# Weights loaded two units at a time into the same ring

### What is the reference?

```python
mod = jnp.dot(silu(c), w_ada) + b_ada              # w_ada is 4096 x 12288
shift, scale, gate_res = jnp.split(mod, 3, axis=-1)
h = _rms(x) * norm_w
h = h * (1.0 + scale) + shift
q, k, v, z_a, f_logit, x_r, z_r = split(h @ w_in)
y_a = (forgetting_attention(q, k, v, f_logit) * silu(z_a)) @ w_br_attn
y_r = (rg_lru(causal_conv(x_r)) * silu(z_r)) @ w_br_rnn
g_a, g_r = split(sigmoid(h @ w_gate + b_gate))
out = (g_a * y_a + g_r * y_r) @ w_out
y = x + gate_res * out
```

### What does the change do?

SyncE's `load` does nothing for an odd unit. For an even unit it loads that unit and the next in one transfer of 1 MB into two neighbouring slots, once both are free: it waits for the subtraction of unit n-3 where it waited for that of unit n-4. There are two `landed` semaphores in place of four, one for each half of the ring; ScalarE waits on that of its unit's half. The rest of SyncE's program keeps its place in the loop over units.

```diff
-        landed = [sem(f"landed{i}") for i in range(LAND)]
+        landed = [sem(f"landed{i}") for i in range(LAND // 2)]
...
-            return src[:, k * UK:(k + 1) * UK, col:col + CW]
+            assert UNITS[n + 1] == (j, k + 1)
+            return src[:, k * UK:(k + 2) * UK, col:col + CW]
...
             def load(n):
+                if n % 2:
+                    return
                 if n >= LAND:
-                    sp_.wait_ge(split_done, n - LAND + 1)
-                sp_.dma_start(land[:, n % LAND], weights(n)).then_inc(landed[n % LAND], 16)
+                    sp_.wait_ge(split_done, n - LAND + 2)
+                pair = land[:, n % LAND:n % LAND + 2].rearrange("p a k n -> p (a k) n")
+                sp_.dma_start(pair, weights(n)).then_inc(landed[n // 2 % 2], 16)
...
             def hi(n):
-                act.wait_ge(landed[n % LAND], n // LAND * 16 + 16)
+                act.wait_ge(landed[n // 2 % 2], n // LAND * 16 + 16)
```

### What does the profiler show before the change?

How to read it: one execution, slowest core, us unless ns; L and a number is a source line. 1 busy time by engine, 2 the same in 40 slices (tenths; PEclk the granted TensorE clock), 3 DMA queues, 4 the chain that set the end, 5 groups by cost and what they waited for, 6 DMA issues and landing times.

```text
span 2660.3 us, 30834 instructions
## 1 busy us (share of the span) xinstructions
PE 2585.8 (97%) x11618; PEld 2134.1 (80%) x11618; DVE 1930.0 (73%) x1949; ACT 1229.5 (46%) x1428; POOL 1.2 (0%) x9
## 2 busy tenths in 40 slices
PE   2999999999999899999999999999999999999999
PEld 2788888888888788777888888878888888888887
DVE  6889999898887556666666666668787878745454
ACT  4554333333343356544656666654343433433333
POOL 0000000000000000000000000000000000000000
PEclk7999999999999999999999999999999999999999
DMA  9999999999998466444666666679898989667675
GB/s 370 327 335 345 330 353 337 338 355 335 348 338 279 128 193 186 120 127 145 196 199 195 199 191 200 197 252 353 306 355 305 353 305 356 216 208 225 209 225 171
DMA packets 351033, 698.71 MB, mean 263 GB/s; under 512 B 26306, under 2 KB 30628, under 8 KB 350628
## 3 DMA queue, kind: packets, MB, share of 16 engines
q1 hardware_dynamic: 350884, 696.74, 78.4%
HBM read 692.45 MB, written 4.19 MB: 262 GB/s over the span
## 4 chain that ended last, share of the span: by engine, by line
PE 93%; DVE 4%; DMA 1%; ACT 1%; issue 1%; SPq 0%; DVEq 0%; ACTq 0%
PE ps_acc L1027 30%; PE ps_acc L1029 30%; PE ps_acc L1036 30%; DVE acc L685 2%; DMA land<-in_w_gate 1%; PE ps_t L1087 1%; PE ps_t L1086 1%; ACT w_hi L510 1%; DVE w_lo L668 1%; PE ps_c L1054 1%; PE ps_t L1131 1%; DMA ada_first<-in_w_ada 0%; PE ps_t L1123 0%; DVE qn L837 0%; PE ps_t L1140 0%
## 5 line engine op out<-in xcount | busy, mean ns | idle before, releaser
L668 DVE TENSOR_TENSOR w_lo<-land,w_hi 128x1024 fp32r<-128x1024 f32 x896 | 1094.7, 1223 | 625.0 <-ACT w_hi L510 624.0
L510 ACT ACTIVATE w_hi<-land 128x1024 fp32r<-128x1024 f32 x896 | 950.5, 1061 | 1285.6 <-PE ps_acc L1029 1069.8
L1027 PE MATMUL ps_acc<-w_hi,h_hi 128*128 128x512 f32 x3072 | 1208.8, 393 | 6.4 <-issue 4.3
L1029 PE MATMUL ps_acc<-w_hi,h_lo 128*128 128x512 f32 x3072 | 1199.4, 390 | 0.0
L1036 PE MATMUL ps_acc<-w_lo,h_hi 128*128 128x512 f32 x3068 | 822.7, 390 | 8.2 <-DVE w_lo L668 8.2
L1036 PEld LDWEIGHTS ps_acc<-w_lo,h_hi 128*128 128x128 f32 x3068 | 576.6, 188 | 130.4 <-DVE w_lo L668 10.3
L1027 PEld LDWEIGHTS ps_acc<-w_hi,h_hi 128*128 128x128 f32 x3072 | 578.4, 188 | 127.2 <-issue 4.3
L1029 PEld LDWEIGHTS ps_acc<-w_hi,h_lo 128*128 128x128 f32 x3072 | 579.0, 188 | 118.3
L685 DVE SCALAR_TENSOR_TENSOR acc<-ada_ring,cvec,acc 128x1024 f32<-128x1024 f32 x217 | 277.7, 1280 | 3.8 <-DMA ada_ring<-in_w_ada 3.5
L926 DVE SCALAR_TENSOR_TENSOR racc<-res_land,cvec,racc 128x1024 f32<-128x1024 f32 x124 | 158.6, 1279 | 1.0 <-DMA res_land<-in_w_ada 1.0
L780 DVE TENSOR_TENSOR store<-ps_acc,store 128x1024 f32<-128x1024 f32 x89 | 108.6, 1220 | 11.8 <-PE ps_acc L1036 11.5
(11 more groups left out here) (168 smaller groups left out, 1027.4 us busy)
## 6 DMA issues: line engine op xcount, KB each, us to landing
land<-in_w_in SPq DMA_DIRECT2D x384, 512.0 KB, 4.9
land<-in_w_gate SPq DMA_DIRECT2D x256, 512.0 KB, 4.5
ada_ring<-in_w_ada SPq DMA_DIRECT2D x224, 512.0 KB, 5.9
res_land<-in_w_ada SPq DMA_DIRECT2D x128, 512.0 KB, 7.1
land<-in_w_out SPq DMA_DIRECT2D x128, 512.0 KB, 4.5
land<-in_w_br_attn SPq DMA_DIRECT2D x64, 512.0 KB, 4.2
land<-in_w_br_rnn SPq DMA_DIRECT2D x64, 512.0 KB, 5.3
ada_first<-in_w_ada SPq DMA_DIRECT2D x32, 512.0 KB, 11.5
```

The costliest lines, as they stand in the source:

```text
L510: act.activation(w_hi[:, n % PARTS], land[:, n % LAND], ACT.Copy).then_inc(hi_rdy, 1)
L668: dve.tensor_tensor(w_lo[:, n % PARTS], land[:, n % LAND], w_hi[:, n % PARTS].bitcast(F32), ALU.subtract).then_inc(split_done, 1)
L1027: pe.matmul(ps_acc[:, par, t], l_hi(kk, t), w_hi[:, n % PARTS, kk], start=first and kk == 0, stop=False)
L1029: ins = pe.matmul(ps_acc[:, par, t], l_lo(kk, t), w_hi[:, n % PARTS, kk], start=False, stop=False)
```

### How fast was the old version?

| what | value |
|---|---|
| time, median of 3 runs | 2666.55 us (2666.18 to 2667.52) |
| the profiled execution's own time | 2662.13 us |
| span of the profile | 2660.3 us |
| TensorE (matmuls) busy | 2585.8 us, 97% |
| VectorE busy | 1930.0 us, 73% |
| ScalarE busy | 1229.5 us, 46% |
| DMA, mean over the span | 263 GB/s |
| chain that ended last | PE 93%, DVE 4%, DMA 1%, ACT 1%, issue 1% |

### Did it help?

Slower: a run takes 3.8% more time than it did.

The changed kernel takes 2770.31 us (median of 4 runs, 2765.45 to 2770.62) where the kernel before takes 2666.36 us (4 runs): a ratio of 1.0385, 95% interval 1.0367 to 1.0403, or 104 us more. The time lies 0.3 us above the top of the forecast range, and the loss is three times that of the likeliest case.

What follows compares the result with a forecast made beforehand. TensorE was taken to bound the kernel, never without a matmul from 133 to 400 us. 2666.5 us plus 30 for the pairs plus 5 for the later stretch and other waits gave about 2701; predicted 2700 us, range 2667 to 2770.

Steps and rivals of the forecast that it cites:

- the likeliest case: Whole kernel: slower by over 0.2%, chance 0.70, with about 2700 us predicted against 2666.5 us before.
- The direction: Whole kernel: slower by over 0.2%, chance 0.70; within 0.2% 0.26, faster by over 0.2% 0.04.
- the weights' later load: Even units' loads, issued one unit later: next to nothing by themselves, as ScalarE has about two microseconds in hand.
- the `w_ada` tiles: Tiles behind an even unit's pair: 5.3 us to their sum, landing 7.5 us, so VectorE stands up to 2.2 us.
- how much of the lateness would be caught in the first stretch: Stretch with `w_ada` tiles: TensorE's lead and a less crowded queue catch much, leaving 0.2 us per pair, about 30 us.
- what the joined pair costs in the later one: Later stretch with `res_land`, plus few places where SyncE waits for something else ahead of a load: some 5 us together.
- The landing of the weights: Weight loads: issue to landing grows from 5.3 us by an estimated 1.5 us to 6.8 us.
- That of a tile: `w_ada` tile behind an even unit's pair: landing goes from 6.0 to 7.5 us, with another 512 KB ahead.
- The row for the weights: Load of the unit rounded at 310.86: issued at 302.00, 8.9 us ahead; after the change at 304.27, 6.6 us ahead.
- just late: Even unit's weights: landing takes 6.8 us where the load is issued 6.6 us ahead of the rounding.
- The other side: Whole kernel: the two rings hold enough, time stays 2666 us, larger transfers return one or two microseconds; within 0.2%: 0.26.

### Why was the prediction wrong, and where it was right?

**The main cause of the 104 us is that transfers are issued one unit later, in a ring of the same size.** With the two units of each pair in two transfers of 512 KB, at the changed kernel's moment, the kernel took 2.55% (67 us) more than before; when ScalarE also waited for both halves 3.30% (89 us); with the 1 MB transfer 3.85% (104 us). Taken in this order, about two thirds are the later issue, a fifth is that an even unit cannot be used until its neighbour has landed, and the last 15 us come with the single transfer. TensorE, which in the kernel before was almost never without a matmul in these stretches, waits. No run had a deeper ring, so it is not shown that depth would give the time back.

**The direction was right, and the place for over half of the loss.** It was forecast that the weights' later load costs next to nothing by itself and that the `w_ada` tiles, issued behind an even unit's pair, come late. With both halves late but the tiles ahead of them (1.1 us earlier than in the kernel before), the first 280 units lost 8 us; with the tiles behind them, 61 us. In the changed kernel 90 of the 109 sums of a tile of an even step began as soon as the tile had landed (within 0.15 us), and 2 of the 108 of an odd step; before it were 7 and 8. With the weights early and the tiles alone late they lost 37 us; the two together cost more than their sum, 61 against 45 us.

**Two terms of the sum failed: how much of the lateness would be caught in the first stretch, and what the joined pair costs in the later one.** The forecast added 35 us where 104 were measured; of the difference 28 us lie in the first stretch and some 38 us in the one with `res_land` tiles.

**The first: how much of the lateness TensorE's lead and the emptier queue would catch.** The forecast left 0.2 us for each pair, 30 us in all; measured were 58.4 us for 139 pairs, 0.42 us each. The lateness is not caught because it goes round. Two pairs share the ring, so the load of units n+4 and n+5 (n even) waits for the subtraction of unit n+1, which VectorE makes after it has summed the tile that was issued behind units n and n+1. The changed kernel's timeline from 379 to 392 us shows one round (start, length, engine, line, in brackets the idle time before it):

```profile
379.11 0.37 SPq L405 DMA_DIRECT2D land<-in_w_in  x1
379.52 1.02 SPq L417 DMA_DIRECT2D ada_ring<-in_w_ada  x2
...
385.57 1.28 DVE L689 SCALAR_TENSOR_TENSOR acc<-ada_ring,cvec,acc 128x1024 f32<-128x1024 f32 x1 [1.89 <-DMA ada_ring<-in_w_ada]
386.77 1.22 DVE L672 TENSOR_TENSOR w_lo<-land,w_hi 128x1024 fp32r<-128x1024 f32 x1
387.91 1.28 DVE L689 SCALAR_TENSOR_TENSOR acc<-ada_ring,cvec,acc 128x1024 f32<-128x1024 f32 x1
389.10 1.22 DVE L784 TENSOR_TENSOR store<-ps_acc,store 128x1024 f32<-128x1024 f32 x1
390.24 1.22 DVE L672 TENSOR_TENSOR w_lo<-land,w_hi 128x1024 fp32r<-128x1024 f32 x1
...
391.48 0.37 SPq L405 DMA_DIRECT2D land<-in_w_in  x1
```

Issue at 379.11, the tile's sum at 385.57, two subtractions, another sum and an accumulator's addition, and the next load into the same slots at 391.48: 12.4 us for four units. The stretch took 11.9 us for four units on average (828.6 us over 278 units), and 11.1 us before. Where the round is longer than TensorE's four units it sets the pace, and no lead grows back. In the kernel before the same tile was issued one unit earlier, and a slot's load waited for one subtraction behind it, not two.

**Two terms were too large, which did not help.** The landing of the weights was to grow by 1.5 us; its median stayed at 5.3 us in the first stretch. That of a tile was to grow by 1.5 us; it grew by 0.6 (6.0 to 6.6). So the lateness was less than forecast, and its price per pair twice as high.

**The row for the weights was read one unit off, so their answer came out by luck.** The forecast took the load issued at 302.00 for that of the unit rounded at 310.86, 8.9 us ahead of its rounding, so that one unit later 6.6 us would be left. Counted through the trace, it is the load of unit 87, rounded at 307.85; that of unit 88, rounded at 310.86, is the one at 304.27, 6.6 us ahead. The next subtraction would have let it go at 307.73, 3.1 us ahead, where landing takes 5.3:

```profile
307.73 2.70 SPq L401 DMA_DIRECT2D land<-in_w_in  x2
307.85 1.06 ACT L510 ACTIVATE w_hi<-land 128x1024 fp32r<-128x1024 f32 x1 [1.66 <-PE ps_acc L1029]
```

So this unit's weights would have landed over 2 us after its old rounding, not "just late". That the weights by themselves still cost only 8 us goes with the rest of the stretch, where a load was issued 8.2 us ahead of its rounding (mean). The tile issued at 302.40, too, belongs to an odd step, which the change leaves where it is; those of even steps had 7.9 us to their sum (mean), near the 7.5 us that the forecast read.

**The second: the joined pair in the later stretch.** All later stretches together were given 5 us, with no term for a pair that lands and comes free as one; the stretch with `res_land` tiles lost 43. Tiles made late by themselves cost nothing there, as they had 10.4 us from issue to sum where those of `w_ada` had 7.7 (means, before). What closes the round there is the pair of weights:

```profile
2014.84 0.38 SPq L405 DMA_DIRECT2D land<-in_w_br_rnn  x1
...
2022.76 1.06 ACT L514 ACTIVATE w_hi<-land 128x1024 fp32r<-128x1024 f32 x1 [4.36 <-DMA land<-in_w_br_rnn]
...
2023.85 1.23 DVE L672 TENSOR_TENSOR w_lo<-land,w_hi 128x1024 fp32r<-128x1024 f32 x1 [1.68 <-ACT w_hi L514]
...
2026.18 1.22 DVE L672 TENSOR_TENSOR w_lo<-land,w_hi 128x1024 fp32r<-128x1024 f32 x1
...
2027.43 0.38 SPq L405 DMA_DIRECT2D land<-in_w_br_rnn  x1
```

7.9 us from the issue to the rounding of the even unit, then its subtraction and the odd unit's, and the next load 12.6 us after the first, where four units had taken 11.2 us. The pair is one thing for its whole way: nothing of it can be used before its last byte, and nothing of its slots is refilled before its last subtraction. With two separate halves issued just as late this stretch lost 2.3 us, with halves that had to be waited for together 19.8 us, and with the single transfer 43.2 us. What makes the single transfer worse than two halves waited for together is not settled. What is measured is that its last byte comes 0.6 us later than that of the two halves (6.9 against 6.3 us, means) and the tile behind it 1.2 us later (8.3 against 7.1 us, means); in the first stretch no such difference shows (5.8 against 6.0 us), and no loss either.

**The other side, that nothing reaches TensorE and larger transfers return a little, did not come about.** The larger transfers gave nothing back: where the weights have the queue to themselves the stretches of 296 and 127 units took 922.8 and 347.3 us, before 921.5 and 347.3. The Trainium skill, "DMA: Bandwidth & Descriptors", section "Bandwidth", advises at least 1 MiB in one transfer for three quarters of the peak. Here the rate fell from 341 to 317 GB/s with it in the first stretch. Transfers of 512 KB, several of them in flight, had already kept the DMA engines 97% busy, and two of 512 KB at the later moment moved 316 GB/s: what fell was the time between issue and use, and the rate with it.

### What carries over to other kernels?

In a ring of fixed size, joining two loads halves the number of places and costs one unit's time of lookahead, and everything issued behind them on the same queue loses it too. Count the round: from the issue of a load, through its landing and every engine that works in program order and must pass before its place is free again, to the next issue into that place; when this is longer than the bottleneck's time for as many units, each round pays the difference, and no lead catches it. Where several transfers are already in flight, look for what the larger one could gain (rate, or issue time on the path) before paying for it with lookahead.

### What else the runs showed

The causes do not add up in the first stretch: weights late 8 us, tiles late 37 us, both 61 us. And putting the tiles in front of the pair mended a third as long as the weights came as a megabyte (39 of 58 us left), but nearly all with halves (8 of 61 us left).

TensorE's granted clock fell from 2.4 to 1.2 GHz for some microseconds at several places within these stretches: 19.7 us in the first and 10.2 us in the second, where the kernel before has 0.3 us and none. At one of them in the changed kernel, below, TensorE had waited 0.41 us for a subtraction at 422 us and 0.57 us for a tile's sum at 424 us (the columns are those of the stretches):

```profile
425.00:431.00 6.00, 6.00 (x19) 5.03 (x20) 3.00 (x3) 0.68 (x1) 0.00 (x0) 0.50 1.05 398
```

At half the clock these 30 us cost at most 15 of the 102 us, and less where TensorE was waiting anyway; by the starts of its matmuls they cost some 13. The 23 us between two halves waited for together and the single transfer in the second stretch are not of this kind: both have 10.2 us at the lower clock there.
